# Weaving two key blocks of the second x group into the first, with eight modulation-row buffers and the modulated tile in PSUM

### What does this kernel compute?

```python
mod = (c @ w_mod[l] + b_mod[l])[:, None, :]
shift, scale, gate = jnp.split(mod, 3, axis=-1)
h = (_standardize(x) * (1.0 + scale) + shift)      # x: 2048 x 1024
proj = h @ w_in[l]                                 # q, k, v, z of three mixers, gates
# then stick-breaking attention, HGRN2 recurrence, short convolution,
# three branch projections merged by gates, w_out, residual, LayerNorm
```

### What was edited?

The second x group gets a buffer of its own (x1) and its load is issued after modulation block 3. The order of turning and modulating becomes a list in which slices of the second group stand between those of the first; with each slice of the second, key blocks 4 and 5 are multiplied. They accumulate in the two banks that turning used as well, so that turning has two banks instead of four in this stage. There are eight buffers for the blocks of w_mod. For the first two groups ScalarE writes the modulated tile back into PSUM and then copies it to the high part, and VectorE subtracts to form the low part; before, ScalarE wrote the high part, VectorE a scaled difference, and GpSimd added the shift. VectorE sums modulation block pair k directly ahead of the low part of slice k (before: pair k+1 ahead of it), and now does all four of the first weight splits and the second group's statistics within the first group's slices. GpSimd standardises two tiles of the second group. The statistics of the later groups move too: the third group's from ahead of block 4 to ahead of block 2, the fourth's from ahead of block 8 to ahead of block 10; the turns of both begin two slices later.

```diff
+TOGETHER = 2
+FIRST_KEYS = 6
+TURNS = [(0, 0), (0, 1), (0, 2), (0, 3), (1, 0), (1, 1), (0, 4), (1, 2), (0, 5), (1, 3), (0, 6), (1, 4), (0, 7), (1, 5), (1, 6), (1, 7)]
+LATE = 2
-MODULATE_AT = {n - (2 if c == NC - 1 else 1): c for n, c in TURN_IN.items()}
+MODULATE_AT = {4: 2, 11: 3, 13: 4}
+STATISTICS_AT = {2: 2, 10: 3}
...
+        wm = [wm_all[:, j, :] for j in range(8)]
...
         def turn_bank(m):
-            return (tp + st_ps)[m % 4]
+            return tp[m % 2] if m < N_FIRST + KD else (tp + st_ps)[m % 4]
+        def bank(n):
+            return (acc + st_ps)[n] if n < FIRST_KEYS else acc[(n - FIRST_KEYS) % NACC]
...
             def load_x(c):
-                after(sp, turned, KD * c)
+                if c >= TOGETHER:
+                    sp.wait_ge(turned, TURNS.index((0 if c == TOGETHER else c - 1, KD - 1)) + 1)
...
-                if m == 2:
                     load_piece(1)
+                if m == 3:
+                    load_x(1)
...
+            turn_x(*TURNS[0])
+            turn_x(*TURNS[1])
+            for i, (c, k) in enumerate(TURNS[:N_FIRST]):
+                if i in (0, 1):
+                    turn_x(*TURNS[i + 2])
+                if i == 3:
+                    turn_x(*TURNS[4])
+                if 3 <= i < N_FIRST - 2:
+                    turn_x(*TURNS[i + 2])
+                for n in (range(WB) if c == 0 else range(WB, FIRST_KEYS)):
+                    product(n, k)
...
             def modulate(c, k):
+                if c < TOGETHER:
+                    nc.scalar.activation(turn_bank(m)[:], turn_bank(m)[:], ACT.Identity, scale=mod[:, 1, k:k + 1],
+                                         bias=mod[:, 0, k:k + 1]).then_inc(y_done, 1)
+                    act.wait_ge(y_done, m + 1)
+                    nc.scalar.activation(h(0, c, k), turn_bank(m)[:], ACT.Copy).then_inc(h_hi_done, 1)
...
             def low_part(c, k):
+                if c < TOGETHER:
+                    nc.vector.tensor_tensor(h(1, c, k), turn_bank(m)[:], h(0, c, k).bitcast(F32), ALU.subtract).then_inc(h_lo_done, 1)
+                    return
...
-            modulation(0)
-            split(0)
-            for k in range(KD):
-                if k + 1 < KD:
-                    modulation(k + 1)
-                low_part(0, k)
-                if k == 2:
+            for c, k in TURNS[:N_FIRST]:
+                if c == 0:
+                    modulation(k)
+                if (c, k) == (0, 0):
+                    split(0)
+                low_part(c, k)
+                if (c, k) == (0, 0):
+                    split(1)
+                if (c, k) == (0, 1):
+                    statistics(1)
+                    invert(1)
+                if (c, k) == (1, 0):
                     split(2)
-            statistics(1)
-            invert(1)
+                    split(3)
```

More of the change, by code:

```diff
@@ L113 @@
 TURN_IN = {WB * c + (WB - 2 if c == LAST_PRE else WB - 1): c + 1 for c in range(1, NC - 1)}
-MODULATE_AT = {n - (2 if c == NC - 1 else 1): c for n, c in TURN_IN.items()}
+TOGETHER = 2
+FIRST_KEYS = 6
+TURNS = [(0, 0), (0, 1), (0, 2), (0, 3), (1, 0), (1, 1), (0, 4), (1, 2), (0, 5), (1, 3), (0, 6), (1, 4), (0, 7), (1, 5), (1, 6), (1, 7)]
+N_FIRST = len(TURNS)
+TURNS += [(c, k) for c in range(TOGETHER, NC) for k in range(KD)]
+LATE = 2
+TURN_AT = {(n + (k + LATE) // KD, (k + LATE) % KD): (c, k) for n, c in TURN_IN.items() if c < NC - 1 for k in range(KD)}
+TURN_AT |= {(n, k): (c, k) for n, c in TURN_IN.items() if c == NC - 1 for k in range(KD)}
+MODULATE_AT = {4: 2, 11: 3, 13: 4}
+STATISTICS_AT = {2: 2, 10: 3}
 N_KEYS = sum(p[0] == "k" for p in PRODUCTS)
@@ L147, in prefix @@
         MOD = 2 * KD
-        hp_hi = sb("hp_hi", [P, KD, PRE_T], F32R)
-        hp_lo = sb("hp_lo", [P, KD, PRE_T], F32R)
+        LAST_AT, LAST_W = CHUNKS[LAST_PRE]
+        hp = [[sb(f"hp{c}_{part}", [P, KD, 512], F32R) for part in ("hi", "lo")] for c in range(TOGETHER)]
+        with nc.sbuf_tensor("a_wm", [P, 8, D], F32) as wm_all:
+            pass
+        hp.append([sb(f"hp{TOGETHER}_{part}", [P, KD, 512], F32R) for part in ("hi", "lo")])
         ho_hi, ho_lo = g["ho_hi"], g["ho_lo"]
+        with nc.sbuf_tensor("a_x1", [P, 4, D], F32) as x1:
+            pass
+        hl_hi, hl_lo = sb("hl_hi", [P, KD, LAST_W], F32R), sb("hl_lo", [P, KD, LAST_W], F32R)
+        hp.append([hl_hi, hl_lo])
         arena = sb("arena", [P, 4 * D])
@@ L177, in prefix @@
         c_loaded, scale_bias = s_("c_loaded"), s_("scale_bias")
-        wm_loaded, wm_used = [s_(f"wm_loaded{i}") for i in range(3)], s_("wm_used")
+        wm_loaded, wm_used = [s_(f"wm_loaded{i}") for i in range(len(wm))], s_("wm_used")
+        rest_loaded, y_done = s_("rest_loaded"), s_("y_done")
         mod_ready = s_("mod_ready")
@@ L181, in prefix @@
         gate_ready, diag_done, gate_rows, gate_done = s_("gate_ready"), s_("diag_done"), s_("gate_rows"), s_("gate_done")
-        x_loaded, w_loaded = [s_(f"x_loaded{i}") for i in range(4)], [s_(f"w_loaded{i}") for i in range(2)]
+        x_loaded, w_loaded = [s_(f"x_loaded{i}") for i in range(8)], [s_(f"w_loaded{i}") for i in range(2)]
         w_hi_done, w_lo_done = s_("w_hi_done"), [s_(f"w_lo_done{i}") for i in range(2)]
@@ L202, in by_act @@
         def by_act(c):
-            return group(c)[::2] if c else group(c)
+            return group(c)[::2] if c >= TOGETHER else group(c)[0:4 - 2 * c]
         def key_cols(n):
@@ L209, in key_cols, with x_tile, x_slot, bank_before @@
             return slice(at, at + width)
+        def x_tile(t):
+            return (x1 if t // 4 == 1 else xt)[:, t % 4, :]
+        def x_slot(t):
+            return t % 4 + 4 * (t // 4 == 1)
         def turn_bank(m):
-            return (tp + st_ps)[m % 4]
+            return tp[m % 2] if m < N_FIRST + KD else (tp + st_ps)[m % 4]
+        def bank(n):
+            return (acc + st_ps)[n] if n < FIRST_KEYS else acc[(n - FIRST_KEYS) % NACC]
+        def bank_before(n):
+            return n - FIRST_KEYS if n < FIRST_KEYS + NACC else n - NACC
         def h(part, c, k):
@@ L219, in h @@
                 return (ho_hi, ho_lo)[part][:, k, HALO:HALO + OWN]
-            return (hp_hi, hp_lo)[part][:, k, at:at + width]
+            return hp[c][part][:, k, :]
         def h_tile(part, t, k):
@@ L224, in h_tile @@
                 return (ho_hi, ho_lo)[part][:, k, HALO + (t - NTP) * P:HALO + (t - NTP + 1) * P]
-            return (hp_hi, hp_lo)[part][:, k, t * P:(t + 1) * P]
+            return hp[t // 4][part][:, k, t % 4 * P:(t % 4 + 1) * P]
         def wk(part, u):
@@ L240, in load_x @@
             def load_x(c):
-                after(sp, turned, KD * c)
+                if c >= TOGETHER:
+                    sp.wait_ge(turned, TURNS.index((0 if c == TOGETHER else c - 1, KD - 1)) + 1)
                 for t in group(c):
-                    sp.dma_start(xt[:, t % 4, :], x[t * P:(t + 1) * P, :]).then_inc(x_loaded[t % 4], 16)
+                    sp.dma_start(x_tile(t), x[t * P:(t + 1) * P, :]).then_inc(x_loaded[x_slot(t)], 16)
             def load_mod(m):
-                after(sp, wm_used, m - 2)
-                sp.dma_start(wm[m % 3], w_mod[(m % 2) * KD + m // 2]).then_inc(wm_loaded[m % 3], 16)
+                after(sp, wm_used, m - len(wm) + 1)
+                sp.dma_start(wm[m % len(wm)], w_mod[(m % 2) * KD + m // 2]).then_inc(wm_loaded[m % len(wm)], 16)
             load_x(0)
             sp.dma_start(c_row, par["c"][0].partition_broadcast(P)).then_inc(c_loaded, 16)
-            for tile, src in ((b_col[:], "b_mod"), (mask[:], "mask"), (lbt[:, 0, :], "lower_bounds")):
-                sp.dma_start(tile, par[src]).then_inc(par_loaded, 16)
+            sp.dma_start(b_col[:], par["b_mod"]).then_inc(par_loaded, 16)
             for m in range(MOD):
@@ L263, in _ @@
                     load_piece(3)
[L264 to L268, removed]
+            for tile, src in ((mask[:], "mask"), (lbt[:, 0, :], "lower_bounds")):
+                sp.dma_start(tile, par[src]).then_inc(rest_loaded, 16)
+            load_x(2)
+            load_piece(4)
+            load_piece(5)
+            load_x(3)
             load_piece(6)
@@ L294, in turn_x @@
             def turn_x(c, k):
-                m = KD * c + k
+                m = TURNS.index((c, k))
                 if k == 0:
                     pe.wait_ge(xhat_done, 4 * min(c, LAST_PRE) + 4)
-                after(pe, h_part, m - 3)
+                if m < N_FIRST + 2:
+                    after(pe, h_lo_done, m - 1)
+                elif m < N_FIRST + KD + 2:
+                    pe.wait_ge(h_part, m - 2 - N_FIRST + 1)
+                elif m < N_FIRST + KD + 4:
+                    pe.wait_ge(low_taken, FIRST_KEYS - 1 + (m - 2) % 4)
+                else:
+                    pe.wait_ge(h_part, m - 4 - N_FIRST + 1)
                 for i, t in enumerate(tiles(c)):
-                    mm = nc.tensor.transpose(turn_bank(m)[:, i * P:(i + 1) * P], xt[:, t % 4, k * P:(k + 1) * P], ident[:])
```

(133 more changed lines are left out.)

9 lines of the change are left out of this document (2 added, 7 removed).

### Where does the old version spend its time?

One profiled execution on the slowest core, in us unless ns is written; L12 is line 12 of the kernel. 1 busy time (PEld: TensorE's weight loads), 2 busy tenths in 40 slices (PEclk: granted clock), 3 DMA queues, 4 the chain that ended last, 5 costly groups with the idle time before them and its releaser, 6 DMA issues. The chain is left out here.

```text
span 847.7 us, 13558 instructions; the slowest of 8 cores (830.3 to 847.7 us)
## 1 busy us (share of the span) xinstructions
PE 760.7 (90%) x5472; PEld 716.1 (84%) x5472; DVE 438.3 (52%) x623; ACT 319.8 (38%) x513; POOL 277.8 (33%) x272
## 2 busy tenths in 40 slices
PE   1579699999999999999999989886999999999785
PEld 1457588999999889988998989876899999999784
DVE  4786555233324330033200488465787888785476
ACT  3315226322112131211311322242777778775331
POOL 0342013110002120112202675423566776785111
PEclk9979799999999999999999989998999999999998
DMA  8773742774422020010202436683876578723661
GB/s 234 248 236 77 198 174 77 200 245 148 164 88 88 1 63 1 2 63 0 63 1 69 132 103 170 166 198 85 200 198 175 143 191 216 197 75 119 182 222 50
DMA packets 52846, 111.53 MB, mean 132 GB/s; under 512 B 4912, under 2 KB 26416, under 8 KB 51760
## 3 DMA queue, kind: packets, MB, share of 16 engines
q1 hardware_dynamic: 38960, 90.74, 37.6%
q10 hardware_dynamic: 13824, 19.93, 7.5%
HBM read 89.68 MB, written 18.87 MB: 128 GB/s over the span
## 5 line engine op out<-in xcount | busy, mean ns | idle before, releaser
L76 POOL TENSOR_TENSOR w_lo<-w_raw,w_hi 128x1024 fp32r<-128x1024 f32 x38 | 93.0, 2449 | 239.5 <-ACT w_hi L70 239.4
L70 ACT ACTIVATE w_hi<-w_raw 128x1024 fp32r<-128x1024 f32 x86 | 90.0, 1058 | 104.1 <-DMA w_raw<-in_w_all 75.7
L84 PE MATMUL a_acc<-w_hi,a_hp_hi 128*128 128x256 f32 x448 | 128.9, 288 | 0.0
L84 PE MATMUL a_acc<-w_hi,a_hp_lo 128*128 128x256 f32 x448 | 126.7, 283 | 0.0
L84 PE MATMUL a_acc<-w_lo,a_hp_hi 128*128 128x256 f32 x448 | 126.6, 283 | 0.0
L84 PE MATMUL a_acc<-a_hp_hi,w_hi 128*128 128x512 f32 (+1 forms) x256 | 101.2, 395 | 5.7 <-POOL a_hp_lo L705 5.7
L84 PE MATMUL a_acc<-a_hp_lo,w_hi 128*128 128x512 f32 (+1 forms) x256 | 96.9, 378 | 0.0
L84 PE MATMUL a_acc<-a_hp_hi,w_lo 128*128 128x512 f32 (+1 forms) x256 | 96.6, 377 | 0.0
L76 DVE TENSOR_TENSOR w_lo<-w_raw,w_hi 128x1024 fp32r<-128x1024 f32 x48 | 69.5, 1451 | 39.6 <-ACT w_hi L70 39.5
L1763 POOL TENSOR_TENSOR c_hit<-c_hit,c_left 128x512 f32<-128x512 f32 (+1 forms) x64 | 74.2, 1161 | 45.6 <-DVE c_left L1628 43.7
L84 PEld LDWEIGHTS a_acc<-w_hi,a_hp_hi 128*128 128x128 f32 x448 | 84.8, 189 | 0.2 <-DVE a_ev L594 0.2
(11 more groups left out here) (240 smaller groups left out, 1817.9 us busy)
## 6 DMA issues: line engine op xcount, KB each, us to landing
w_raw<-in_w_all SPq DMA_DIRECT2D x86, 512.0 KB, 4.9
a_arena<-in_x SPq DMA_DIRECT2D x16, 512.0 KB, 7.9
values<-a_ev ACTq DMA_DIRECT2D x32, 256.0 KB, 2.4
keys<-a_ev ACTq DMA_DIRECT2D x24, 256.0 KB, 3.4
a_ev<-in_w_mod SPq DMA_DIRECT2D x11, 512.0 KB, 5.7
a_arena<-in_w_mod SPq DMA_DIRECT2D x8, 512.0 KB, 4.5
k_hl<-keys SPq DMA_DIRECT2D x8, 512.0 KB, 8.9
c_k_hl<-keys SPq DMA_DIRECT2D x8, 512.0 KB, 8.5
```

Of the source, the lines that this page charges most:

```text
L70: return nc.scalar.activation(w["hi"][unit % 2][:, cols], w["raw"][place][:], ACT.Copy)
L76: return engine.tensor_tensor(w["lo"][unit % 2][:, cols], w["raw"][place][:], w["hi"][unit % 2][:, cols].bitcast(F32), ALU.subtract)
L84: mm = nc.tensor.matmul(out, a, b, start=start and n == 0, stop=stop and n == 2)
```

### How long did it take before?

| what | value |
|---|---|
| median of 3 runs | 846.42 us (843.01 to 846.88) |
| the profiled execution, its own time | 849.45 us |
| span of its slowest core (core 3) | 847.7 us |
| spans of all cores | 830.3 to 847.7 us |
| PE, DVE, ACT, POOL busy in the span | 760.7, 438.3, 319.8, 277.8 us |
| PE busy in 0 to 30 us | 4.7 us |
| PE busy in 30 to 60 us | 22.3 us |
| PE busy in 60 to 100 us | 31.4 us |
| PE busy in 100 to 160 us | 58.6 us |

### Did it help?

The kernel now needs 3.3% more time.

| | before | after |
|---|---|---|
| median | 844.71 us (4 runs) | 875.46 us (4 runs) |
| ratio, 95% interval | | 1.033 (1.028 to 1.039): slower |
| slowest core of the profiled execution | 847.7 us (core 3) | 870.9 us (core 4) |
| its first instruction of the second stage's products | 460.1 us | 486.5 us |
| the same, median over the 8 cores | 455.4 us | 478.0 us |

The loss is there before the second stage starts: 26.4 us from slowest core to slowest core, 22.6 us in the median. Core 4 alone reached that point at 458.6 us before and at 486.5 us after.

What follows compares the result with a forecast made beforehand. The prediction took VectorE to become the limit in the first 130 us, the only part touched. From 846.4 us it took 5 us gained and added 1.5 us given back: about 843 us, range 832 to 853.

Steps and rivals of the forecast that it cites:

- VectorE limits the weave; its steps are 6.2 us a pair: First two groups' slices: VectorE becomes the limit; one first-group and one second-group slice together take 6.2 us.
- Blocks 0 to 5 end near 86 us, where before they ended near 83, so the weave gives nothing back: First key blocks: slices, weight splits and pairs on VectorE end near 86 us, before near 83; no gain from the weave.
- The third group is turned near 96 us instead of 99.8, which gains 5 us: Third group's turn: loaded and measured earlier, ready near 96 us instead of 99.8, a gain of 5 us.
- The fourth group's statistics, moved behind block 9, give back 1 to 2 us: Fourth group's statistics, moved behind block 9: a loss of 1 to 2 us, entered as 1.5 us in the sum.
- The strongest way to the other side: VectorE and ScalarE handshakes 1 us longer a slice over 16 slices, thin TensorE bursts at the lower clock: about 858 us.

### Why was the prediction wrong?

It gave 843 us with a range of 832 to 853. The median measured was 875 us, and the ratio to the kernel before is 1.033 (1.028 to 1.039).

The main cause is that the fourth x group's work was moved behind key evictions, by a change that made these evictions late as well. Its statistics were moved from ahead of key block 8 to ahead of block 10, and its modulation from ahead of the eviction of block 10 to ahead of that of block 11. On the slowest core of the changed kernel the evictions of blocks 7, 8 and 9 each stood 5.6 to 6.0 us for a key store to land, block 9 was evicted at 136.8 us, and TensorE stood 18.2 us for a group whose load had been issued 42 us before the turn (11.7 to 18.8 us over the cores). Until then little had been lost: block 11, in which that turn stands, began at 127.2 us, where before it was 127.0 on the same core; in the median over the cores it began 1.6 us later.

With both places put back (statistics even ahead of block 6) and the whole weave kept, the kernel took 854.3 us, 0.6% more than before instead of 3.3%. With the statistics alone put ahead of block 6 it still took 2.8% more, so most of the return came with the modulation: it had stood behind an eviction that the stores held back to 133 to 141 us. With both places changed in the old kernel it took 857.6 us, 1.2% more. So neither the weave nor the places alone make the loss.

Point by point:

- *VectorE limits the weave; its steps are 6.2 us a pair.* Right in mechanism and nearly in size: from one modulation pair to the next the trace shows 5.9 us (57.15 to 63.05 us). The terms that it names add up to 6.05 us, not 6.2. Between the steps VectorE idles 1.45 and 0.58 us for ScalarE, so the two engines limit it in turn.
- *Blocks 0 to 5 end near 86 us, where before they ended near 83, so the weave gives nothing back.* Both were misread or missed by about 3 us. On core 3 they ended at 87.2 us before (80.1 to 87.5 over the cores) and at 84.7 us after (82.3 to 84.7), with the second group's square root near 35 us where its statistics had been put near 39.
- *The third group is turned near 96 us instead of 99.8, which gains 5 us.* It was turned at 92.97 us on that core, 6.8 us earlier (91.76 instead of 97.09 us on core 4). Part of the gain was then spent: block 10 stood 2.9 to 4.3 us for its bank, since the eviction of block 6 waited 10.2 to 11.6 us for a store. On core 4 block 10 started at 118.95 instead of 119.95 us, and behind that wait ran at the lower clock.
- *The fourth group's statistics, moved behind block 9, give back 1 to 2 us.* This is the step that failed. The same move alone in the old kernel cost 11 us (856.3 against 845.4 us), and in the changed kernel TensorE waited 11.7 to 18.8 us. The old trace had the numbers: on its core 4 block 9 was evicted at 126.8 us, the turn was due at 127.0 us, and statistics and normalisation take some 9 us (137.98 to 146.9 us after). They cannot start at 127 and be hidden before 127. The prediction saw that the work came later, but did not lay its length beside the moment at which it is needed.
- *A term put at nothing: the fourth group's modulation, moved behind the eviction of block 10.* It has no price in the sum. It cost nothing seen in the old kernel (1.012 with it, 1.014 without), but with the weave, the statistics early, putting it back took the ratio from 1.028 to 1.006.
- *Not foreseen: the evictions as a chain.* With two eviction buffers, and each store issued behind the next eviction, one store landing lies between two evictions. The median landing of a key store of 256 KB on core 4 went from 3.3 to 5.8 us, and the chain ran at 6.2 to 6.6 us a block (117.6, 124.0, 130.6, 136.8 us) where TensorE needs about 5.5 (24 matmuls, one every 0.23 us). It also began later: the third group's modulation was put ahead of the eviction of block 4 instead of block 6, and on core 4 blocks 4 and 5 were evicted at 105.2 us instead of 96.9 and 98.4. No run put that back. With each store issued one eviction earlier, and the statistics ahead of block 6, the kernel took 849.2 and 853.3 us, against 864.2 to 871.5 with the early statistics alone.
- *The strongest way to the other side: longer handshakes in the weave, about 858 us.* The direction came, but not by that way; the steps of the weave were as long as summed.

The Trainium skill, in "DMA: Bandwidth & Descriptors", section "Issuing engines are not separate DMA queues", says that transfers started by different engines share the same 16 DMA engines and interleave. The trace is in line with it: the stores of blocks 4 and 5, issued by ScalarE at 106.7 us, follow four x loads of 512 KB that SyncE issued at 104.5 us, and the next eviction waited 11.3 us for them, twice as long as the later ones. No run took the loads away, so that they are the reason is not shown.

Left open: why key stores landed later, whether the third group's modulation, put back behind blocks 4 and 5, would start the chain earlier, and what the 0.6% of the weave with the places back consists of. The wait for block 10's bank, 5.5 to 7.8 us over the cores with the places back, is TensorE's longest between 100 and 180 us there and was not removed.

### What carries over to other kernels?

When work is moved behind another item in an engine's program order, find the moment at which that item really runs, add the moved work's length, and compare with when its result is needed; a free engine says nothing about it. An eviction that waits for the store of the eviction before last, with that store issued behind the last eviction, is a chain with one store landing a link: issue the store first (with the statistics early, that took this kernel from 864 us or more to 849 and 853 us), or keep statistics and modulation of later tiles ahead of it. When a change both restructures and re-places work, time the two apart before judging either: here the restructuring with the work put back cost 0.6% and the places 1.2%, but both together 3.3%.

### What did the runs show of the hardware?

- Key stores of the same size landed at different speeds. In the kernel before, the median landing of those of 256 KB was 3.3 to 3.5 us on all 8 cores. In the changed kernel it was 4.9 to 5.8 us on cores 0, 1, 4 and 5 and 3.4 to 3.9 us on the others. In the changed kernel the cores also ran more in step: blocks 0 and 1 were evicted at 79.6 to 82.0 us over the cores, where before it was 64.1 to 71.0 us. That stores collide when the cores run in step is a guess that no run tested.
- After 18 us of standing, TensorE came back at the lower of its two clocks: on the slowest core the granted clock of 147 to 150 us was 0.50, and 1.00 again in 155 to 160 us. After only 4.0 us of standing it was the same: 0.50 in 118 to 124.5 us. While it was 0.50, three slices behind the long wait took 1.7, 1.7 and 1.5 us instead of 0.9 each, some 2.2 us together, and the 13 matmuls behind the short one came one every 0.43 instead of 0.23 us, some 2.6 us; both are estimates from these rows.
- On core 4 the second stage began 27.9 us later than before (486.5 against 458.6 us). The wait of 18.2 us and the 2.2 us at the lower clock behind it are most of that; two more waits of 1.8 and 1.9 us stand at 165.3 and 199.7 us, and the rest was not followed.
